# Moving the copies of the turned probabilities from VectorE to ScalarE in a sliding-window attention layer

### What does this kernel compute?

```python
def sliding_window_sink_attention(q, k, v, sinks):
    ...
    kb, vb = band(k), band(v)
    s = jnp.einsum('bnqhgd,bnkhd->bnhgqk', qb, kb).astype(jnp.float32) * (Dh ** -0.5)
    ...
    in_window = (diff >= 0) & (diff < WINDOW)
    ...
    s = jnp.where(valid[None, :, None, None], s, -jnp.inf)
    ...
    p = jax.nn.softmax(jnp.concatenate([s, sink], axis=-1), axis=-1)[..., :-1]
    out = jnp.einsum('bnhgqk,bnkhd->bnqhgd', p.astype(v.dtype), vb)
    return out.reshape(B, S, Hq, Dh)

...
q = rotary((hn @ swa_w_q[j]).reshape(B, S, SWA_Q_HEADS, HEAD_DIM), pos)
o = sliding_window_sink_attention(q, k_shared, v_shared, swa_sinks[j])
h = h + o.reshape(B, S, SWA_Q_HEADS * HEAD_DIM) @ swa_w_o[j]
```

### What was edited?

The two functions `swa` of ScalarE and VectorE are changed. VectorE's loses all eight calls of `probs_out`. ScalarE's gets a `probs_out` of its own with the same waits and the same shape, called eight times, and two of its `hi` steps move: `hi(n+5)` from ahead of the exponentials of pair 3 to behind those of pair 4, and `hi(n+6)` from behind `contexts(1)` to behind the exponentials of pair 5. PE's list, POOL's and SP's are as before. The new function takes 8 lines and the new calls another 8, so that VectorE's lines stand 16 further down after it.

```diff
@@ -1000,6 +1000,14 @@
+                def probs_out(p):
+
+                    for h in (2 * p, 2 * p + 1):
+                        act.wait_ge(probs_turned, at.head + h + 1)
+                        if h >= 4:
+                            act.wait_ge(probs_used, at.head + h - 3)
+                        nc.scalar.activation(head_pT[h % 4], C[:, 2 + h % 2, 0:SEEN], ACT.Copy).then_inc(probs_copied, 1)
+
                 hi(n + 2)
                 query(0)
                 query(1)
@@ -1009,21 +1017,29 @@
                 exps("swa", 1, at)
                 query(2)
                 exps("swa", 2, at)
-                hi(n + 5)
+                probs_out(0)
                 exps("swa", 3, at)
+                probs_out(1)
                 query(3)
                 contexts(0, at, "swa")
+                probs_out(2)
                 exps("swa", 4, at)
+                hi(n + 5)
                 contexts(1, at, "swa")
-                hi(n + 6)
+                probs_out(3)
                 contexts(2, at, "swa")
                 exps("swa", 5, at)
+                hi(n + 6)
                 contexts(3, at, "swa")
                 exps("swa", 6, at)
+                probs_out(4)
                 exps("swa", 7, at)
+                probs_out(5)
                 contexts(4, at, "swa")
                 contexts(5, at, "swa")
+                probs_out(6)
                 hi(n + 7)
+                probs_out(7)
                 contexts(6, at, "swa")
                 contexts(7, at, "swa")
                 hi(n + 8)
@@ -1574,35 +1590,27 @@
-                probs_out(0, at)
                 maxima("swa", 3, at, bank)
                 shares("swa", 2, at)
                 rope_(qT, 2, at.rot, 0)
-                probs_out(1, at)
                 shares("swa", 3, at)
                 contexts(0, at, "swa")
                 maxima("swa", 4, at, bank)
-                probs_out(2, at)
                 rope_(qT, 3, at.rot, 1)
                 contexts(1, at, "swa")
                 lo(n + 5)
                 shares("swa", 4, at)
                 maxima("swa", 5, at, bank)
                 contexts(2, at, "swa")
-                probs_out(3, at)
                 maxima("swa", 6, at, bank)
...
```

More of the change, by code:

```diff
@@ L1595, in swa @@
                 shares("swa", 5, at)
-                probs_out(4, at)
                 maxima("swa", 7, at, bank)
                 shares("swa", 6, at)
-                probs_out(5, at)
                 contexts(4, at, "swa")
@@ L1602, in swa @@
                 contexts(5, at, "swa")
-                probs_out(6, at)
                 lo(n + 6)
-                probs_out(7, at)
                 lo(n + 7)
```

### What did one profiled run look like?

The page is one execution under the profiler, slowest core; times in us unless marked ns, Lnnn a source line. Parts: engine busy times, 40 slices in busy tenths (PEclk is TensorE's granted clock), DMA queues, the critical chain, the costliest instruction groups (busy, mean ns, idle before and its releaser), DMA issues.

```text
span 1779.0 us, 24765 instructions
## 1 busy us (share of the span) xinstructions
PE 1759.9 (99%) x9876; PEld 1512.8 (85%) x9878; DVE 1183.9 (67%) x1242; ACT 869.0 (49%) x1076; POOL 63.0 (4%) x102
## 2 busy tenths in 40 slices
PE   9999999999999999999999999999999999999998
PEld 7888888888888888888888888888888888788887
DVE  7676576557566565556666766666686666876665
ACT  7545464445555455445333466533453434553343
POOL 1000000000120000000000000000000000210000
PEclk9999999999999999999999999999999999999999
DMA  9526355555555355555555553556555555246552
GB/s 320 180 93 215 119 189 192 191 195 190 181 177 200 134 168 189 189 189 178 191 187 189 190 169 119 178 189 198 180 191 195 183 189 189 97 153 202 194 183 95
DMA packets 215394, 318.03 MB, mean 179 GB/s; under 512 B 5617, under 2 KB 175745, under 8 KB 215314
## 3 DMA queue, kind: packets, MB, share of 16 engines
q1 hardware_dynamic: 210514, 300.96, 50.7%
q0 software_dynamic: 4800, 15.94, 2.8%
HBM read 315.83 MB, written 1.05 MB: 178 GB/s over the span
## 4 chain that ended last, share of the span: by engine, by line
PE 93%; DVE 4%; ACT 2%; issue 1%; DMA 0%; POOL 0%; DVEq 0%; SPq 0%; ACTq 0%
PE Y L2039 29%; PE C L1876 22%; PE C L1880 12%; PE C L1978 4%; PE C L1941 3%; PE Y L1853 3%; PE Y L1941 2%; PE C L1943 2%; PE Y L1928 2%; PE Y L1943 1%; PE C L1997 1%; PE Y L2235 1%; PE C L2107 1%; DVE xn L1253 1%; PE C L2606 1%
## 5 line engine op out<-in xcount | busy, mean ns | idle before, releaser
L1208 DVE TENSOR_TENSOR w_lo<-raw,w_hi 128x2048 fp32r<-128x2048 f32 x275 | 629.4, 2290 | 290.3 <-ACT w_hi L686 290.1
L686 ACT ACTIVATE w_hi<-raw 128x2048 fp32r<-128x2048 f32 x282 | 538.5, 1910 | 262.1 <-PE Y L2039 164.1
L1876 PE MATMUL C<-at_hl,w_hi 128*128 128x512 f32 x1424 | 338.7, 390 | 0.0
L1876 PEld LDWEIGHTS C<-at_hl,w_hi 128*128 128x128 f32 x1424 | 265.1, 188 | 53.6
L2039 PE MATMUL Y<-w_hi,hid_h 128*128 128x512 f32 x696 | 217.0, 393 | 0.9 <-issue 0.8
L2039 PE MATMUL Y<-w_lo,hid_h 128*128 128x512 f32 x696 | 215.1, 390 | 0.0
L2039 PE MATMUL Y<-w_hi,hid_l 128*128 128x512 f32 x696 | 214.6, 390 | 0.0
L1880 PEld LDWEIGHTS C<-at_hl,w_lo 128*128 128x128 f32 x1424 | 182.7, 191 | 7.0
L1880 PE MATMUL C<-at_hl,w_lo 128*128 128x256 f32 x1424 | 184.9, 283 | 0.0
L2039 PEld LDWEIGHTS Y<-w_lo,hid_h 128*128 128x128 f32 x696 | 130.7, 188 | 28.1
L2039 PEld LDWEIGHTS Y<-w_hi,hid_l 128*128 128x128 f32 x696 | 130.7, 188 | 27.9
(11 more groups left out here) (332 smaller groups left out, 2274.0 us busy)
## 6 DMA issues: line engine op xcount, KB each, us to landing
raw<-in_ffn_w_in SPq DMA_DIRECT2D x88, 1024.0 KB, 5.1
raw<-in_w_ff SPq DMA_DIRECT2D x64, 1024.0 KB, 5.4
raw<-in_ffn_w_out SPq DMA_DIRECT2D x44, 1024.0 KB, 5.1
raw<-in_w_mem_kv SPq DMA_DIRECT2D x16, 1024.0 KB, 5.8
raw<-in_w_qkv SPq DMA_DIRECT2D x12, 1024.0 KB, 5.3
raw<-in_sb_w_qkv SPq DMA_DIRECT2D x12, 1024.0 KB, 5.2
raw<-in_w_in_ab SPq DMA_DIRECT2D x8, 1024.0 KB, 10.3
raw<-in_w_mem_q SPq DMA_DIRECT2D x8, 1024.0 KB, 5.1
```

What stands on the lines that cost most here:

```text
L686: nc.scalar.activation(w_hi[:, n % RING, :], raw[:, n % RAW, :], ACT.Copy).then_inc(hi_split, 1)
L1208: V.tensor_tensor(w_lo[:, n % RING, :], raw[:, n % RAW, :], w_hi[:, n % RING, :].bitcast(f32), ALU.subtract).then_inc(lo_split, 1)
L1876: mm(tiles(C[:, 2 * pair + i, :], 2), wh[:, k, i * P:(i + 1) * P], hl[:, k, :, :], start=k == 0, stop=False)
```

### How long did it take before?

| what | value |
|---|---|
| median of 3 runs | 1780.66 us (1780.62 to 1780.76) |
| the profiled execution itself | 1780.77 us |
| its span, first to last instruction | 1779.0 us |
| granted clock of TensorE, mean | 0.999 |
| busy: PE, PEld, DVE, ACT, POOL | 1759.9, 1512.8, 1183.9, 869.0, 63.0 us |
| chain of work that ended last | PE 93%, DVE 4%, ACT 2%, issue 1% |
| the sliding layer on PE, its first scores to its last output rows | about 1527 to 1586 us |

### Faster or slower?

Run time stayed within half a per cent, up by 0.17%.

| what | before | after |
|---|---|---|
| median of 14 runs | 1780.74 us (1780.59 to 1782.38) | 1784.93 us (1783.22 to 1785.53) |
| ratio, 95% interval | | 1.0017 (1.0010 to 1.0024) |
| the profiled execution, its span | 1780.77, 1779.0 us | 1784.87, 1783.1 us |
| scores of pair 0 to the next layer's first PE step | 1527.04 to 1585.91 = 58.87 us | 1526.82 to 1590.01 = 63.19 us |

A forecast was written before the change was run, and what follows sets the result against it. PE, busy 99% of the span, was taken to bound the kernel, so only its waits could change. Its delay at the last of three places, +2.5 us on 1780.77, gave 1783.3 us; own range 1782.6 to 1784.0, 8-in-10 range 1780.8 to 1784.5.

The forecast's parts named there:

- the three places: PE ahead of its first output rows, its second output rows and context 5: 1.00, 1.89 and 2.5 us late.
- the clock: Rival: PE's clock halves in the idle ahead of the second output rows; +5.4 us, 1786.1; chance 0.05.
- First place: `hi(n+5)` ahead of context 1 on ScalarE: VectorE's half 1.00 us late, PE idle over 1 us before first output rows.
- Second place: `hi(n+6)` ahead of context 3 on ScalarE: PE's second output rows 1.89 us late, some 2 us idle in one piece.
- The copy: One moved copy on ScalarE: 0.39 us from start to start, 0.78 a pair, bounds 0.26 to 0.55.
- Third place: Copies of pair 5 on ScalarE: PE waits for them ahead of context 5, 2.5 us late.
- The rest costs nothing: After context 5, copies of pair 7, SP's load and POOL's scalings of pairs 4 to 7 have room: no delay.

The follow-up runs named there:

- E5: The changed kernel with 15 matmuls of zeros put into PE's idle ahead of its second output rows; 1783.36 us, ratio 1.0012.
- E2: The changed kernel with only `hi(n+5)` put back, behind the copies of pair 0; `hi(n+6)` stays ahead of context 3; 1782.30 us, ratio 1.0008.
- E3: The changed kernel with only `hi(n+6)` put back, behind context 1; `hi(n+5)` stays behind the exponentials of pair 4; 1781.40 us, ratio 1.0001.
- E1: The changed kernel with both `hi` steps put back and the copies left on ScalarE; 1780.18 us against 1780.85 before, ratio 0.9996.
- E6: The changed kernel with VectorE's `lo(n+6)` moved directly behind the shares of pair 6, off POOL's scaling of pair 7; 1783.99 us, ratio 1.0014.
- E4: The kernel before, copies left on VectorE, with only ScalarE's two `hi` steps moved as in the change; 1783.50 us, ratio 1.0013.
- E7: E1 with VectorE's `lo(n+5)` moved from ahead of the shares of pair 4 to behind the maxima of pair 5; 1779.81 us, ratio 0.9993.

### Why was the prediction right, and where not?

The direction, the three places and the size of what they cost held: 2.5 was forecast, and E5, which has only these, measured 2.48. The change itself lost 4.2. 1783.3 lies with its five lower runs (1783.22 to 1783.62); the other nine are all above the stated range, and so is the median, 1.6 above the forecast. What came on top is the clock, which had a chance of 0.05, and POOL's wait, which was put at nothing and which the clock set off.

- **First place**: forecast over 1 us of idle ahead of the first rows, measured 1.25. Less the 0.22 by which the layer begins sooner, the rows were forecast at 1553.87 and came at 1553.91. The wait ahead of the scores of pair 6 stayed (0.69 for 0.67), and the one ahead of context 3 went.
- **Second place**: forecast 1.89 late, about 2 us of idle in one piece; measured 1.67 on the clock of the trace, 1.89 with the 0.22, and 1.93 of idle. E2 and E3 show that it hangs on `hi(n+6)`: the gap stays with it and goes without it.
- **The copy**: taken at 0.39 from start to start; in the trace of after a context follows the pair that starts at 1553.25 at 1553.99, so 0.37 each. The listed length of one is 0.478 (the row below; a timeline row of two gives the stretch of both), inside the 0.45 to 0.52 that was named. VectorE's busy time fell by 6.0 and not by the 8.8 that was taken from listed lengths, which overlap their neighbours; the sum did not use it. E1 shows that they cost PE nothing but the third place.

```profile
L1009 ACT ACTIVATE arena<-C 128x384 f32<-128x384 f32 x16 | 6.8, 478 | 1.7 <-PE C L2303 1.6
```

- **Third place**: 0.6 ahead of context 5 was forecast. In the profiled run it is not there, since PE itself came late; E5, with the clock held, shows 0.59 and a layer of +2.48 for the +2.5 of the sum.
- **The clock**, a rival given 0.05: this is what failed. It fell in the profiled run, and E5's 1.57 says that it, with what it set off, is what lies between the forecast and the median; by E6, 0.63 of this stay without POOL's wait and 0.94 go with it. The reason for the low chance was that 1.75 us of idle in the stretch of the earlier trace rows left the clock at 1.00; but that idle was in pieces. The price was mis-sized the other way, twice: 2.86 for a whole pass at half rate, measured 1.60, because the clock came back before the pass ended (the last two groups of its matmuls took 0.65 and 0.63, near the 0.62 of before, not 1.05); and the 1786.1 added the pass to the full +2.5, though a pass that ends later no longer waits for the copies of pair 5.
- **"The rest costs nothing"**, for the scalings of pairs 5 to 7: failed in the profiled run. It counted when a scaling starts, and not what VectorE does beside it. With the pass late by 1.6, `lo(n+6)` began 0.25 behind the scaling of pair 7: 3.66 for 1.61, a wait of 0.73. In E5 it began 0.67 behind and PE had no wait; E6 moved it away.

The profiled run's sum, as lateness in the layer: 1.89 at the second rows, 1.60 for the clock, -0.15 between the contexts of pairs 4 and 5, 0.89 at turn 7 with POOL's wait, and 0.09 up to the end: 4.32.

What stays open: why the clock fell in some runs only. The five lower runs of the change list a mean clock of 0.999, and eight of the nine upper ones 0.998. Of E6's 11 runs, with an idle as long as the change's, nine list 0.998 and two 0.999; of E2's, four 0.998, and of E4's, with the idle in two pieces, five. The mean does not say where the clock fell: E7's profiled run lists 0.998 with 1.00 throughout this layer. The traces show only profiled runs, and none of the change in which the clock stayed.

### What carries over to other kernels?

Here 16 copies that went to an engine with idle time were cheap; what cost was the order in which that engine then did its steps. Replay the strict queue with the durations of the trace, step by step, and ask of each moved step who is waiting for the one behind it: here a `hi` that nobody needed soon stood ahead of a context that PE needed now. When a change lengthens an idle of PE or joins two into one, look at the granted clock in the windows behind it, and when it shifts work in time, at what POOL and VectorE then do side by side.

### What did the runs show of the hardware?

The clock fell behind an idle of 1.93 us (granted 0.50 in 1564 to 1566); the pass behind it took 1.6 us more, and the layer, by E5 and E6, lost 0.83 by it. In the profiled runs it stayed at 1.00 through idles of 1.24 and 0.69 in E3, of 1.13, 0.66, 1.08 and 0.78 in E4's profiled run, and where 1.81 of the idle was filled with zeros in E5. POOL's two scalings of pair 7 took 3.66 us instead of 1.61 beside VectorE's `lo`, and `lo` itself, in the change, 2.50 instead of 2.28:

```profile
1570.51 2.50 DVE L1224 TENSOR_TENSOR w_lo<-raw,w_hi 128x2048 fp32r<-128x2048 f32 x1
```

So POOL lost 2.05 us by this meeting and VectorE 0.22. In E1, E3, E5 and E7 the scaling began 0.67 us ahead of the same `lo` instead of 0.25; there it kept its 1.61 and `lo` took 3.09. Which engine is held up turned here on less than half a microsecond of start.
